# Decoder trunk on one core: filler moved in two stages, first rows tile by tile, and a fused row maximum

### What does this kernel compute?

```
for l in range(DEPTH):
    h = rmsnorm(x, norm1)
    parts = h @ w_in                       # columns for all mixers and four gates
    o_a = sparse attention (indexer, top k, softmax)
    o_b = retention;  o_c = HGRN2
    o_d = Mamba-2: causal conv of width 4, silu, chunked scan, gated rmsnorm
    up = branches @ w_branch;  g = sigmoid(gates)
    x = x + sum(g * up) @ w_out
    x = x + swiglu(rmsnorm(x))
```

### What was edited?

The prologue now works by token tile: x comes in five transfers, the first weight block in four, `norm1_g` as 16 rows that PE turns, the products of the first tiles start between the transposes of tiles 1 and 2, and the four tiles go on side by side. The work on `lb_param` and on the gather rows moves behind the first normalisation. In both attentions the bias and the row extreme become one fused operation with negated scores (minimum in place of maximum). `share_c` gets one more point, ahead of the first chunk. The scan's weights move filler from ahead of `d_weights` and behind `d_y` to ahead of `d_y`.

```diff
-        def first_weights(sp, l):
+        def first_weights(sp, l, c0=0, c1=KC):
...
-            if c == 0 and k == 0:
-                pe.wait_ge(S("first_in"), 16 * (layer[0] + 1))
+            if c % 2 == 0 and k == 0 and layer[0] == 0:
+                pe.wait_ge(of((0, "p"), f"first_part{c // 2}"), 16)
...
-            if k == 0:
-                pe.wait_ge(S("gx_ready"), KC * layer[0] + c + 1)
+            if k < NT and c % 4 == 0 and layer[0] == 0:
+                pe.wait_ge(S("gx_ready"), 2 * k + c // 4 + 1)
...
-                    sp.dma_start(xnat[:, 0:4, :], inp["x_prompt"]...).then_inc(S("x_in"), 16)
-                    first_weights(sp, 0).then_inc(S("first_in"), 16)
+                    sp.dma_start(g1nat[0:2 * KC, :], inp["norm1_g"].rearrange("l (c p) -> (l c) p", p=P)).then_inc(S("g1_in"), 16)
+                    sp.dma_start(xnat[:, 0, :], prompt[:, 0, :]).then_inc(S("x_in0"), 16)
+                    sp.dma_start(xnat[:, 1, :], prompt[:, 1, :]).then_inc(S("x_in1"), 16)
+                    first_weights(sp, 0, 0, 2).then_inc(S("first_part0"), 16)
+                    sp.dma_start(xnat[:, 2, :], prompt[:, 2, :]).then_inc(S("x_in2"), 16)
...
+                    turn(0)
+                    turn(1)
+                    for c in range(2):
+                        for k in range(2):
+                            product(pe, k, c)
+                    turn(2)
+                    turn(3)
+                    turn(4)
+                    for c in range(2):
+                        for k in range(2, NT):
+                            product(pe, k, c)
...
+                        act.activation(xT[:, cs, t0:t0 + m], src, ACT.Copy).then_inc(S("x_taken"), 1)
+                        act.activation(squared[:, cs, t0:t0 + m], src, ACT.Square).then_inc(S("x_squared"), 1)
...
+                        dve.tensor_tensor(gx[:, cs, t0:t0 + m], xT[:, cs, t0:t0 + m], bc(g1_both[:, cs], 2, m), ALU.mult).then_inc(S("gx_ready"), 1)
...
+            if l == 0:
+                shift_lb(dve)
+                find_rows(dve)
+                finish_lb(dve)
...
-                    fill_to("pe", pe, starts[2])
-                    rms_pe(pe, l)
+                        for c in range(2, KC):
+                            if c == 4:
+                                rms_pe(pe, l)
+                            for k in range(NT):
+                                product(pe, k, c)
...
-                                dve.scalar_tensor_tensor(St[:, n % 2, 0:L], ps[n % 2][:, 0:L], 0.125, bias[:, 0:L],
-                                                         ALU.mult, ALU.add).then_inc(S("att_biased"), 1)
-                                dve.wait_ge(S("att_biased"), n + 1)
-                                dve.tensor_reduce(mx[:, n % 2, 0:1], St[:, n % 2, 0:L], AX, ALU.max, negate=True).then_inc(S("att_max"), 1)
+                                dve.tensor_tensor_reduce(St[:, n % 2, 0:L], ps[n % 2][:, 0:L], bias[:, 0:L], -0.125, 3.0e38,
+                                                         ALU.add, ALU.min, mx[:, n % 2, 0:1]).then_inc(S("att_biased"), 1)
...
-                            dve.tensor_tensor(dst, dst, add, ALU.add).then_inc(S("bias_added"), 1)
-                        dve.tensor_reduce(mx[:, g:g + 1], St[:, g, :], AX, ALU.max, negate=True).then_inc(S("smax_ready"), 1)
+                            dve.tensor_tensor_reduce(dst, dst, add, -1.0, mx[:, g:g + 1] if c else 3.0e38, ALU.add, ALU.min,
+                                                     mx[:, g:g + 1]).then_inc(S("bias_added"), 1)
...
-            share_c = Share("wb20", [2] + [1] * 8)
+            share_c = Share("wb20", [2] + [1] * 9)
...
                     ins.then_inc(S("conv_in_taken"), 1)
+                    share_c.point("act", act)
...
-            share = Share("gate31", [5, 2] + [2, 2, 2, 2, 1] * 5)
+            share = Share("gate31", [5, 2] + [1.5, 1.5, 2.75, 2.75, 0.5] * 5)
```

More of the change, by code:

```diff
@@ L683, in _, with turn @@
-                    pe.wait_ge(S("x_taken"), KC)
+                    def turn(tt):
+                        pe.wait_ge(S(f"x_in{tt}"), 16)
+                        t0, m = tiles[tt]
+                        for u in (2 * tt, 2 * tt + 1) if tt < NT else (2 * NT,):
+                            if u >= 4:
+                                pe.wait_ge(S("x_squared"), u - 3)
+                            for c in range(4) if tt < NT else range(KC):
+                                dst = ps[XBANKS[u % 4]][:, c * m:c * m + m]
+                                mm = pe.transpose(dst, xnat[0:m, tt, (u % 2 * 4 + c) * P:(u % 2 * 4 + c) * P + P], ident[0:m, 0:m])
+                            mm.then_inc(S("x_turned"), 1)
@@ L690, in _ @@
[L690 to L697, removed]
+                    for u in range(UNITS):
+                        tt = u // 2
+                        t0, m = tiles[tt]
+                        cs = slice(u % 2 * 4, u % 2 * 4 + 4) if tt < NT else slice(0, KC)
+                        src = ps[XBANKS[u % 4]][:, 0:(4 if tt < NT else KC) * m].rearrange("p (c n) -> p c n", n=m)
+                        act.wait_ge(S("x_turned"), u + 1)
+                        act.activation(xT[:, cs, t0:t0 + m], src, ACT.Copy).then_inc(S("x_taken"), 1)
+                        act.activation(squared[:, cs, t0:t0 + m], src, ACT.Square).then_inc(S("x_squared"), 1)
@@ L699, in _ @@
                 @begin.vector
                 def _(dve):
[L701 to L707, removed]
@@ L734, in trunk, with find_rows @@
+        def find_rows(dve):
+            dve.wait_ge(of((0, "p"), "pages_in"), 16)
+            by_chunk = pages_.rearrange("p (b c g) -> p b c g", b=NB, g=4)
+            for pg in range(4):
+                r = slice(pg * 32, pg * 32 + 32)
+                to = rows_at[r, :].rearrange("p (b c) -> p b c", b=NB)
+                ins = dve.tensor_scalar(to, by_chunk[r, :, :, pg], 32.0, K("block")[r], ALU.mult, ALU.add)
+            vch.link(dve, ins)
         begin_ = parts[0]
@@ L2272, in _ @@
                     mm.then_inc(S("conv_in_turned"), 1)
+                    share_c.point("pe", pe)
                     for c in range(8):
```

112 lines of the change are left out of this document (65 added, 47 removed).

### What does the profiler show before the change?

The page is one execution under the profiler, slowest core; times in us unless marked ns, Lnnn a source line. Parts: engine busy times, 40 slices in busy tenths (PEclk is TensorE's granted clock), DMA queues, the critical chain, the costliest instruction groups (busy, mean ns, idle before and its releaser), DMA issues.

```text
span 3342.6 us, 44683 instructions
## 1 busy us (share of the span) xinstructions
PE 3193.2 (96%) x17782; PEld 2266.4 (68%) x17782; DVE 1764.2 (53%) x3105; ACT 786.7 (24%) x1721; POOL 682.6 (20%) x680
## 2 busy tenths in 40 slices
PE   8999899999999899999999989999999999999999
PEld 4634545687678678888855435457866776888887
DVE  3257398144544456675513664970555434766753
ACT  2232323222423211010012233231233332101000
POOL 0010322201221243341001004122012222333410
PEclk9999999999999999999999999999999999999999
DMA  5222256634132132222223214557241321322222
GB/s 164 83 86 75 87 205 199 248 95 146 64 112 74 42 130 84 93 76 76 89 87 117 78 49 167 167 176 258 79 143 56 133 77 55 115 76 85 86 73 75
DMA packets 270420, 365.98 MB, mean 109 GB/s; under 512 B 32830, under 2 KB 167230, under 8 KB 270084
## 3 DMA queue, kind: packets, MB, share of 16 engines
q1 hardware_dynamic: 226844, 260.33, 23.6%
q0 software_dynamic: 21504, 75.51, 6.8%
q10 hardware_dynamic: 21864, 27.28, 2.3%
HBM read 312.77 MB, written 50.31 MB: 109 GB/s over the span
## 4 chain that ended last, share of the span: by engine, by line
PE 85%; DVE 8%; ACT 4%; issue 2%; DMA 1%; ACTq 0%; POOL 0%; DVEq 0%; POOLq 0%
PE ps L2775 28%; PE ps L475 24%; PE ps L469 16%; PE ps L1804 1%; PE ps L1266 1%; DVE arena L1100 1%; DVE arena L1099 1%; PE ps L1285 1%; PE ps L466 1%; PE ps L1326 1%; ACT branchT L1368 1%; PE ps L998 1%; PE ps L969 1%; DMA g_both<-in_norm_g 1%; PE ps L980 1%
## 5 line engine op out<-in xcount | busy, mean ns | idle before, releaser
L475 PE MATMUL ps<-hT,ring 128*128 128x272 f32 x3072 | 756.3, 400 | 30.3 <-ACT xT L529 10.8
L475 PEld LDWEIGHTS ps<-hT,ring 128*128 128x128 f32 x3072 | 576.3, 193 | 169.3 <-issue 29.8
L469 PE MATMUL ps<-ring,hT 128*128 128x512 f32 (+2 forms) x1312 | 556.5, 566 | 20.0 <-ACT stage L555 14.5
L469 PEld LDWEIGHTS ps<-ring,hT 128*128 128x128 f32 (+1 forms) x1312 | 222.9, 189 | 251.3 <-issue 219.4
L2775 PE MATMUL ps<-hT,ring 128*128 128x272 f32 x1136 | 275.7, 392 | 0.0
L475 PE MATMUL ps<-branchT,ring 128*128 128x272 f32 x1024 | 249.7, 399 | 9.8 <-ACT arena L524 5.0
L2775 PEld LDWEIGHTS ps<-hT,ring 128*128 128x128 f32 x1136 | 215.8, 190 | 44.5
L475 PEld LDWEIGHTS ps<-branchT,ring 128*128 128x128 f32 x1024 | 193.0, 192 | 60.4 <-ACT arena L524 10.7
L2775 PE MATMUL ps<-arena,ring 128*128 128x272 f32 x720 | 172.7, 393 | 0.5 <-issue 0.5
L2775 PEld LDWEIGHTS ps<-arena,ring 128*128 128x128 f32 x720 | 136.6, 190 | 29.4 <-issue 1.3
L1099 DVE MAX8 branchT<-arena 32x8 f32<-32x2080 f32 x64 | 148.2, 2316 | 2.2
(11 more groups left out here) (510 smaller groups left out, 4759.3 us busy)
## 6 DMA issues: line engine op xcount, KB each, us to landing
ring<-in_w_in SPq DMA_DIRECT2D x44, 2048.0 KB, 8.5
ring<-in_w_gu SPq DMA_DIRECT2D x44, 1024.0 KB, 6.9
spill<-stage ACTq DMA_DIRECT2D x72, 256.0 KB
arena<-spill SPq DMA_DIRECT2D x16, 1024.0 KB, 5.2
ring<-in_w_branch SPq DMA_DIRECT2D x16, 1024.0 KB, 5.4
ring<-in_w_down SPq DMA_DIRECT2D x8, 1536.0 KB, 6.6
ring<-in_w_down SPq DMA_DIRECT2D x8, 1280.0 KB, 5.9
ring<-in_w_out SPq DMA_DIRECT2D x4, 2048.0 KB, 9.9
```

What stands on the lines that cost most here:

```text
L469: mm = pe.matmul(bank[0:m, 0:w], (gx if scaled_later else hT)[:, c, t0:t0 + m], slot3(j)[:, c, 0:w], start=(c == 0), stop=(c == kn - 1))
L475: mm = pe.matmul(bank[:, 0:HALF], slot3(j)[:, c, at:at + P], src, start=(c == 0), stop=(c == kn - 1))
```

### What were the times without the change?

| | |
|---|---|
| median of 3 runs | 3344.99 us (3342.24 to 3346.87) |
| profiled execution | 3344.37 us, its span 3342.6 us |
| PE busy | 3193.2 us of the span |
| mean granted clock of TensorE | 0.990 |
| first matmul / first projection | 12.79 / 25.28 us |
| second layer starts its projections | 1680.39 us |

### Faster or slower?

The edit saved 1.0% of the run time.

| | median us | runs | ratio to before (95%) |
|---|---|---|---|
| before, beside it | 3345.93 | 3342.24 to 3346.96 | |
| the change | 3310.20 | 3307.77 to 3313.64 | 0.9896 (0.9879 to 0.9913) |

The profiled execution took 3310.21 us, its span is 3308.4 us, 34.2 less than before.

The account below looks back on a forecast made before the run. The prediction took PE as the bound, busy 3193.2 of 3342.6 us. Gains of 12.5 (start), 5.2 (convolution), 9.8 (scan), 4.0 (attentions) and 1.0 us (sample tokens) summed to 32.5, giving 3312 us; 3299 to 3327 held 8 in 10.

### What carries over to other kernels?

Where an in-order engine empties banks between its other work, put its points just past the start of a product, and keep a table change and other work from coming between a block's end and the next evictions. With filler behind the scan's end that was worth some 25 us here, beside the 35.7 of the whole change. Count half-clock stretches apart before a profile is read for a few us, and price a wait by its length, and its clock by undoing it over several runs. When a load seems slow, swap its neighbours in the queue before blaming its shape, and look at what stands second in line.

### What did the hardware show unexpectedly?

- The same code has some of its half-clock stretches in other places from run to run (13 of 17 recur); the same wait of 1.49 us was followed by one or not.
- A load of 8 KB in 4-byte pieces lands after 6.6, 10.4 or 22 to 23 us, by what stands ahead of it and beside it.
- In `conv` DVE's operation on 512 columns takes 1.31 us instead of 0.75 when POOL adds beside it (from 998.24 on), so the last chunk takes 7.2 us where the others take 3.5. POOL's additions suffer too, 1.21 us instead of 0.76. In the kernel before, POOL starts at 1020.80, behind DVE's last chunk, and both keep 0.75 and 0.76. DVE's timeline of the changed kernel:

```profile
994.44 0.75 DVE L2287 SCALAR_TENSOR_TENSOR arena<-branchT,layer_params,arena 128x512 f32<-128x512 f32 x1
...
999.15 1.31 DVE L2287 SCALAR_TENSOR_TENSOR arena<-branchT,layer_params,arena 128x512 f32<-128x512 f32 x1
```
